# Reordering the first transfers of an eight-core encoder layer: x ahead of constants, vectors and folded tables

## Chip, cores and metric

The kernel runs on the 8 cores of one Trainium2 chip, each with its own program launch and no traffic between cores. Every core computes the outputs of 32 of the 256 tokens. The time is device microseconds of the slowest core, lower being better. A profile is one execution recorded by the hardware profiler.

## What is computed

One layer of an encoder on 256 tokens of width 2048, all in float32. Cut to what matters here:

```python
h = layer_norm(x, ln_emb_g, ln_emb_b)
z = h @ w_in + b_in            # 13 thousand columns: q, k, v, gates, low-rank decays
y_a = neighbourhood_attention(na_q, na_k, na_v, na_rpb) @ w_proj_a
la = log_sigmoid(gk_lr @ gk_up + gk_bias) / 16        # forward and backward decays
o = gla_chunked(gq, gk, gv, la_f) + flipped backward pass
y_b = (rms_norm(o) * gla_norm_g * silu(g_out)) @ w_proj_b
merged = sigmoid(gate_a) * y_a + sigmoid(gate_b) * y_b
h = layer_norm(2**0.25 * h + merged @ w_out, ln_a_g, ln_a_b)
ple = (p @ w_ple) * sigmoid(h @ w_ple_gate)
y_c = peer(h, peer_wq, sub_keys, peer_u, peer_v)      # 128 gathered experts per token
out = layer_norm(2**0.25 * h + y_c + ple, ln_b_g, ln_b_b)
```

## The kernel before

Each core streams all the weights of the layer once through a ring in SBUF of nine slots (RING = 9), one tile of 128 partitions by 2048 float32 (1 MB) per slot. The order of the tiles is the list STREAM, 181 positions, written out by a planner. It begins gq 0, gq 1, rank 0, gq 2, up 0, gq 3, gq 4, gq 5, up 1 (positions 0 to 8), then gq 6, gq 7 and nq 0. "gq" and "nq" are queries, "rank" the low-rank decay projection (half a tile) and "up" its expansion (128 KB). Later come tiles that all tokens need ("heavy": gk, nk, nv) between tiles that only the core's own tokens need ("light"), then the output projections and at the end two times 32 gathers of expert rows, which GpSimd issues.

SyncE (block `sp`, lines 333 to 353) issues every transfer but these gathers, three small loads and the keys, one after the other in one queue. For a position of 9 or more it first waits until TensorE has used the tile nine positions before (tile_used, counted by TensorE after each tile). Ahead of the tiles it issues: the first 256 columns of the constants, which hold the identity and the group matrix (128 KB, line 333); the table of vectors, which holds gains, shifts and biases per feature (28.5 KB, line 334); x in four transfers of 512 KB, two for each block of 128 tokens (line 338); and four transfers of folded tables, each four rows of 6 KB (line 341). The rest of the constants (728 KB) goes just ahead of up 0 (line 344).

The beginning on the other engines: VectorE takes the statistics of the first block of x when its two halves have landed (x_landed), ScalarE normalises that block (L770) and VectorE the second one (L922). TensorE waits for

```python
pe.wait_ge(ident_landed, 32)      # constants and vectors, 16 each
```

then transposes 32 tiles of x (L400). ScalarE (L776) and VectorE (L928) copy them to h_features with gain and shift out of the vectors. Before its first product with weights TensorE waits for

```python
pe.wait_ge(feat_act, 4)
pe.wait_ge(feat_dve, 4)
pe.wait_ge(fold_landed, 16 * 4)   # all four transfers of folded tables
pe.wait_ge(consts_set, 1)
```

A light tile's product begins with a small matmul that puts its bias, a folded table, into PSUM (`spread`). All of TensorE's matmuls but the transposes of x show as line 384, that of a helper. After position 2 TensorE goes through the tiles in order; ScalarE and VectorE take the low-rank result, compute the log decays and hand them back.

Of the kernel before, what the change touches and what calls it, by code (L numbers as in the profile page):

```python
# [29 lines left out]
FOLD = P // OWN  # L30
# [89 lines left out]
K_SAME = K_GROUP + P  # L120
# [29 lines left out]
def encoder_layer(nc, x_in, consts, vectors, folded, na_bias, w_in, w_rank, decay_up,  # L150
# [4 lines left out]
    with ExitStack() as ctx:  # L155
        def sb(name, cols, dt=F32):
            return ctx.enter_context(nc.sbuf_tensor(name, [P, cols], dt))

        def sem(name):
            return ctx.enter_context(nc.semaphore(name))  # L160

        ring = sb("weight_ring", RING * TILE)
        const = sb("constants", K_COLS)
        vec = sb("vector_table", V_COLS)
        fold = sb("folded_tables", 3 * FW)
# [90 lines left out]
        def slot(pos, a=0, b=TILE, p0=0, p1=P):  # L256
            s = pos % RING * TILE
            return ring[p0:p1, s + a:s + b]
# [4 lines left out]
        ident_landed, fold_landed, tables_landed, own_landed, keys_landed = (sem(n) for n in (  # L263
            "ident_landed", "folded_landed", "tables_landed", "own_landed", "keys_landed"))
# [54 lines left out]
        @block.sync  # L319
        def _(sp):  # L320
            def source(m, k):

                whole = {"pa": w_proj_a, "pb": w_proj_b, "wo": w_out, "wq": peer_wq, "pg": w_ple_gate, "ple": w_ple}
                if m in whole:
                    return slot(AT[m, k]), whole[m][k * P:(k + 1) * P, :]
                if m in IN_AT:
                    return slot(AT[m, k]), w_in[IN_AT[m] + k]
                if m == "rank":
                    return slot(AT[m, k], 0, KC * 64), w_rank

                return slot(AT[m, k], 0, GLA_K, 32 * k, 32 * (k + 1)), decay_up[k]

            sp.dma_start(const[:, 0:K_SAME], consts[:, 0:K_SAME]).then_inc(ident_landed, 16)
            sp.dma_start(vec[:], vectors).then_inc(ident_landed, 16)
            for tt in range(BLOCKS):
                for half in range(2):
                    a = tt * D + half * (D // 2)
                    sp.dma_start(xn[:, a:a + D // 2],
                                 x_in[2 * tt + half]).then_inc(x_landed[2 * tt + half], 16)
            for r in range(4):  # L340
                sp.dma_start(fold[32 * r:32 * r + FOLD, :], folded[r]).then_inc(fold_landed, 16)
            for pos, (m, k) in enumerate(STREAM):
                if (m, k) == ("up", 0):
                    sp.dma_start(const[:, K_SAME:K_COLS], consts[:, K_SAME:K_COLS]).then_inc(tables_landed, 16)
                if pos >= RING:

                    sp.wait_ge(tile_used, pos - RING + 1)
                dst, src = source(m, k)
                sp.dma_start(dst, src).then_inc(landed[pos % RING], 16)

            sp.wait_ge(out_ready, 1)
            sp.dma_start(out, tmp[:]).then_inc(out_stored, 16)
            sp.wait_ge(out_stored, 16)
# [953 lines left out]
```

## Time and profile before

| | us |
|---|---|
| median of 3 runs | 789.39 (788.96 to 789.61) |
| the profiled execution | 789.17 |
| its span on the slowest core (core 0) | 787.2 |
| span on the other cores | 783.3 to 787.2 |
| TensorE matmuls busy | 511.2 (65%) |
| VectorE, ScalarE, GpSimd busy | 145.4, 64.4, 98.9 |
| bytes moved per core | 259.73 MB, mean 330 GB/s |
| chain that ended last | DMA 59%, TensorE 26%, GpSimd 7% |

The span runs from the first to the last instruction of a core. The chain is followed back from the last instruction, at each step to what released it. In rows, PE is TensorE, DVE VectorE, ACT ScalarE, POOL GpSimd, SPq the queue of SyncE. The DMA share is the mean busy share of the core's 16 DMA engines.

### The profile page before, as it was taken

What the parts mean: (1) busy time and instruction counts of PE and PEld (TensorE: products, weight loads), DVE (VectorE), ACT (ScalarE), POOL (GpSimd) and SP (SyncE); (2) the same over time, 40 slices, a digit from 0 to 9 for tenths busy, and PEclk for the clock granted to TensorE, in tenths of its full rate; (3) what the DMA queues carried; (4) which work ended last, traced back from release to release, by engine and by line L of the source; (5) the groups of instructions that cost most, each with busy time, mean ns of one, the idle gap of its engine ahead of it and who ended that gap; (6) DMA issues with size and microseconds to landing.
All of it is one profiled execution on the core that took longest, in us unless ns stands there. A gap on an engine that the chain in (4) does not pass through costs nothing.

```text
span 787.2 us, 6519 instructions; the slowest of 8 cores (783.3 to 787.2 us)
## 1 busy us (share of the span) xinstructions
PE 511.2 (65%) x2874; PEld 236.3 (30%) x2874; DVE 145.4 (18%) x241; ACT 64.4 (8%) x114; POOL 98.9 (13%) x71
## 2 busy tenths in 40 slices
PE   2899999877998887677965556665421000156664
PEld 2446555555675664453501001110000000000000
DVE  4212000003120010001000001007106997500001
ACT  2152111000020110011000001001000000000000
POOL 0000000000000000000000000000114889422210
PEclk9968989988899879998566556656555555555555
DMA  8999999999999999999999999999996999999994
GB/s 268 335 343 341 338 339 346 335 341 336 346 342 341 330 335 339 348 336 333 345 341 338 333 338 344 341 342 336 335 320 250 316 341 339 344 332 340 335 346 174
DMA packets 36555, 259.73 MB, mean 330 GB/s; under 512 B 4240, under 2 KB 4368, under 8 KB 5424
## 3 DMA queue, kind: packets, MB, share of 16 engines
q1 hardware_dynamic: 27056, 190.81, 71.5%
q0 software_dynamic: 9472, 68.52, 25.5%
q8 instruction: 22, 0.36, 0.2%
q14 instruction: 5, 0.04, 0.0%
HBM read 259.05 MB, written 0.26 MB: 329 GB/s over the span
## 4 chain that ended last, share of the span: by engine, by line
DMA 59%; PE 26%; POOL 7%; ACT 3%; DVE 2%; issue 2%; SPq 0%; POOLq 0%; DVEq 0%; ACTq 0%
PE psum L384 26%; DMA weight_ring<-w_in 18%; DMA weight_ring<-peer_v,expert_index 13%; POOL weight_ring L376 7%; DMA weight_ring<-w_out 7%; DMA weight_ring<-peer_wq 7%; DMA weight_ring<-w_ple 5%; DMA weight_ring<-w_ple_gate 3%; DMA weight_ring<-w_proj_b 3%; DMA weight_ring<-w_proj_a 2%; DMA x_normed<-x_in 1%; DVE decay_logs L936 1%; DVE decay_logs L941 1%; PE psum L400 1%; ACT decays L789 0%
## 5 line engine op out<-in xcount | busy, mean ns | idle before, releaser
L384 PE MATMUL psum<-h_features,weight_ring 128*128 128x160 f32 (+2 forms) x800 | 156.6, 361 | 18.4 <-DMA weight_ring<-w_in 18.4
L384 PEld LDWEIGHTS psum<-h_features,weight_ring 128*128 128x128 f32 (+1 forms) x800 | 139.4, 211 | 46.9 <-DMA weight_ring<-w_in 24.5
L384 PE MATMUL psum<-weight_ring,expert_weight_sel 128*32 128x512 f32 x256 | 61.0, 1046 | 121.9 <-DMA weight_ring<-peer_v,expert_index 121.9
L384 PE MATMUL psum<-weight_ring,transposed_a 128*32 128x512 f32 x384 | 76.3, 897 | 51.2 <-DMA weight_ring<-w_ple_gate 30.6
L376 POOL DMA_INDIRECT weight_ring<-peer_u,expert_index x32 | 57.8, 1806 | 365.3 <-PE psum L384 355.6
L384 PE MATMUL psum<-weight_ring,h_features 128*32 128x512 f32 (+1 forms) x640 | 71.2, 565 | 7.5 <-DMA weight_ring<-w_in 7.5
L1173 DVE SCALAR_TENSOR_TENSOR weight_ring<-weight_ring,x_normed 128x2048 f32<-128x2048 f32 x32 | 72.0, 2288 | 9.7 <-DMA weight_ring<-peer_u,expert_index 9.7
L384 PEld LDWEIGHTS psum<-weight_ring,expert_weight_sel 128*32 128x32 f32 x256 | 6.5, 139 | 176.5 <-issue 89.7
L376 POOL DMA_INDIRECT weight_ring<-peer_v,expert_index x32 | 39.1, 1222 | 58.5 <-PE psum L384 50.9
L384 PEld LDWEIGHTS psum<-weight_ring,transposed_a 128*32 128x32 f32 x384 | 10.1, 132 | 106.9 <-DMA weight_ring<-w_ple_gate 51.8
L384 PE MATMUL psum<-weight_ring,transposed_b 128*32 128x512 f32 x128 | 28.9, 1002 | 19.7 <-DMA weight_ring<-w_out 19.0
L384 PEld LDWEIGHTS psum<-weight_ring,h_features 128*32 128x32 f32 x640 | 17.7, 117 | 44.5 <-issue 27.5
L364 POOL DMA_DIRECT2D x_normed<-keys x1 | 0.5, 538 | 176.7 <-PE psum L384 176.7
L384 PE MATMUL psum<-constants,decay_logs 128*128 128x288 f32 x64 | 21.5, 462 | 0.5 <-DVE decay_logs L941 0.5
L384 PE MATMUL psum<-weight_ring,na_out_t 128*32 128x512 f32 x64 | 14.4, 988 | 11.2 <-DMA weight_ring<-w_proj_a 11.2
L384 PE MATMUL psum<-weight_ring,decays 128*32 128x512 f32 x128 | 17.3, 631 | 6.5 <-DMA weight_ring<-w_in 6.5
L959 DVE TENSOR_SCALAR keys_by_feature<-psum,vector_table 128x160 f32<-128x160 f32 (+1 forms) x12 | 4.2, 410 | 90.9 <-PE psum L384 90.9
L1180 DVE SCALAR_TENSOR_TENSOR folded_sum<-residual,psum 128x512 f32<-128x512 f32 x1 | 0.7, 686 | 97.7 <-PE psum L384 97.7
L384 PEld LDWEIGHTS psum<-weight_ring,transposed_b 128*32 128x32 f32 x128 | 3.3, 136 | 44.0 <-DMA weight_ring<-w_out 42.5
L384 PEld LDWEIGHTS psum<-constants,decay_logs 128*128 128x128 f32 x64 | 12.0, 204 | 12.2 <-issue 8.9
L400 PE MATMUL psum<-constants,x_normed 128*128 128x128 f32 x32 | 5.3, 345 | 14.5 <-ACT x_normed L770 14.5
L869 ACT ACTIVATE folded_tmp<-folded_sum,small 128x512 f32<-128x512 f32 x2 | 1.4, 722 | 148.3 <-DVE small L1075 148.3
(169 smaller groups left out, 254.0 us busy)
## 6 DMA issues: line engine op xcount, KB each, us to landing
weight_ring<-w_in SPq DMA_DIRECT2D x104, 1024.0 KB, 21.7
weight_ring<-w_proj_b SPq DMA_DIRECT2D x16, 1024.0 KB, 25.5
weight_ring<-w_out SPq DMA_DIRECT2D x16, 1024.0 KB, 26.8
weight_ring<-peer_wq SPq DMA_DIRECT2D x16, 1024.0 KB, 26.5
weight_ring<-w_ple_gate SPq DMA_DIRECT2D x16, 1024.0 KB, 27.2
weight_ring<-w_proj_a SPq DMA_DIRECT2D x8, 1024.0 KB, 19.6
x_normed<-x_in SPq DMA_DIRECT2D x4, 512.0 KB, 6.9
weight_ring<-w_ple SPq DMA_DIRECT2D x2, 1024.0 KB, 40.2
```

The source lines that it names most:

```text
L364: pool.dma_start(key_t, keys).then_inc(keys_landed, 16)
L376: pool.indirect_dma_start(out=slot(GATHERS + n), out_offset=None, in_=peer_u if n < SLOTS else peer_v, in_offset=bass.IndirectOffsetOnAxis ...
L384: return pe.matmul(dst, lhs, rhs, start=start, stop=stop, skip_group_check=True)
L400: ins = pe.transpose(bank(c // 2, c % 2 * T + tt * P, c % 2 * T + (tt + 1) * P), xn[:, a:a + P], ident)
L869: act.activation(tmp[:], cur[:], ACT.Square, bias=small[:, 1:2], accum_out=small[:, 2:3]).then_inc(ln_square, 1)
L936: dve.tensor_scalar(logs[:, d * half:(d + 1) * half], ps[:, 0:half], 0.0, None, ALU.min).then_inc(z_min, 1)
L941: dve.tensor_tensor(v, v, logs_abs[:, d * half:(d + 1) * half], ALU.subtract).then_inc(logs_ready, 1)
L959: ins = dve.tensor_scalar(dst[:, fb * step:fb * step + tokens], bank(fb // 2, o, o + tokens), column(at + fb), None, ALU.add)
L1173: dve.scalar_tensor_tensor(out=slot(pos), in0=slot(pos), scalar=1.0, in1=rows, op0=ALU.mult, op1=ALU.mult, accum_out=hidden[:, g:g + 1]).t ...
L1180: ins = dve.scalar_tensor_tensor(out=cur[:], in0=rest[:], scalar=1.0, in1=bank(LIGHT_BANK["y"]), op0=ALU.mult, op1=ALU.add, accum_out=smal ...
```

## The change

The four transfers of x go first. The identity follows them, then the first weight tile. The vectors go behind position 0, and the four folded tables one each behind positions 2, 3, 4 and 5, that is ahead of positions 3 to 6. Sizes, semaphores, waits and everything on the other engines stay as they are.

```diff
-            sp.dma_start(const[:, 0:K_SAME], consts[:, 0:K_SAME]).then_inc(ident_landed, 16)
-            sp.dma_start(vec[:], vectors).then_inc(ident_landed, 16)
             for tt in range(BLOCKS):
                 for half in range(2):
                     a = tt * D + half * (D // 2)
                     sp.dma_start(xn[:, a:a + D // 2],
                                  x_in[2 * tt + half]).then_inc(x_landed[2 * tt + half], 16)
-            for r in range(4):
-                sp.dma_start(fold[32 * r:32 * r + FOLD, :], folded[r]).then_inc(fold_landed, 16)
+            sp.dma_start(const[:, 0:K_SAME], consts[:, 0:K_SAME]).then_inc(ident_landed, 16)
             for pos, (m, k) in enumerate(STREAM):
+                if pos == 1:
+                    sp.dma_start(vec[:], vectors).then_inc(ident_landed, 16)
+                if 3 <= pos <= 6:
+                    r = pos - 3
+                    sp.dma_start(fold[32 * r:32 * r + FOLD, :], folded[r]).then_inc(fold_landed, 16)
                 if (m, k) == ("up", 0):
```

## Rows read from the trace of the kernel before

**Rows 1.** The cores: span, mean granted clock of TensorE.

```profile
core 0: 787.2 us, clock 0.708
core 1: 787.2 us, clock 0.699
core 2: 784.9 us, clock 0.711
core 3: 784.8 us, clock 0.711
core 4: 784.1 us, clock 0.704
core 5: 783.3 us, clock 0.705
```

**Rows 2.** The page, busy tenths of the DMA engines in 40 equal slices.

```profile
DMA  8999999999999999999999999999996999999994
```

**Rows 3.** Windows, core 0: stretch, length, engines' busy us (instructions), TensorE clock, DMA.

```profile
core 0: us, PE busy (x) PEld busy (x) DVE busy (x) ACT busy (x) POOL busy (x), PEclk, DMA share, GB/s
...
0.80:1.60 0.80, 0.00 (x0) 0.00 (x0) 0.17 (x2) 0.00 (x0) 0.00 (x0) 1.00 0.00 0
...
2.00:4.00 2.00, 0.00 (x0) 0.00 (x0) 0.00 (x0) 0.00 (x0) 0.00 (x0) 1.00 0.69 132
...
14.00:18.00 4.00, 3.47 (x17) 3.50 (x18) 2.41 (x5) 0.68 (x2) 0.00 (x0) 1.00 1.01 414
...
64.00:136.00 72.00, 71.52 (x394) 43.10 (x394) 2.06 (x10) 10.06 (x21) 0.00 (x0) 0.92 1.00 341
136.00:345.00 209.00, 173.45 (x1136) 118.24 (x1128) 21.04 (x46) 15.06 (x41) 0.54 (x1) 0.88 1.00 340
```

**Rows 4.** The chain that ended last, core 0: start us, us, what.

```profile
2.12 6.46 DMA x_normed<-x_in
...
14.53 4.03 PE psum L400 x20
...
18.64 3.76 ACT h_features L776 x8
...
22.47 14.23 PE psum L384 x90
```

**Rows 5.** Timeline of SyncE's queue, core 0: constants, x, gq 0, up 0, gq 3, gq 4, position 38.

```profile
0.75 0.37 SPq L333 DMA_DIRECT2D constants<-consts  x1
...
1.65 1.85 SPq L338 DMA_DIRECT2D x_normed<-x_in  x4
...
5.30 0.88 SPq L349 DMA_DIRECT2D weight_ring<-w_in  x2
...
8.12 0.71 SPq L349 DMA_DIRECT2D weight_ring<-decay_up  x1
...
8.87 1.77 SPq L349 DMA_DIRECT2D weight_ring<-w_in  x3
...
9.40 0.46 SPq L349 DMA_DIRECT2D weight_ring<-w_in  x1
...
120.20 0.33 SPq L349 DMA_DIRECT2D weight_ring<-w_in  x1
```

**Rows 6.** Issues to landing, us last: constants, gq 0, up 0, gq 3, gq 4.

```profile
constants<-consts SPq DMA_DIRECT2D x1, 128.0 KB, 2.1
...
weight_ring<-w_in SPq DMA_DIRECT2D x1, 1024.0 KB, 11.3
...
weight_ring<-decay_up SPq DMA_DIRECT2D x1, 128.0 KB, 19.3
...
weight_ring<-w_in SPq DMA_DIRECT2D x1, 1024.0 KB, 20.9
...
weight_ring<-w_in SPq DMA_DIRECT2D x1, 1024.0 KB, 23.2
```

**Rows 7.** Line 349 from 20 to 140 us, 40 tiles each: core 0, core 1.

```profile
DMA to landing us min/median/max: 9.7/16.8/22.2
...
DMA to landing us min/median/max: 12.0/18.5/25.0
```

## Prediction

> **What bounds the kernel.** I read the spans of the cores first, then stretches of the slowest core, the chain of waits up to the first weight tile, the transfers that SyncE issues, and what each needs to land. Core 0 is the slowest at 787.2 us [rows 1]; the execution's own time is 789.17 us, so 1.97 us lie outside the span, and I leave them as they are. The sum is made against 789.17, which is 0.22 under the median shown (789.39). 0.2% of that median is 1.58 us, about what a measurement of this kernel can tell from no change: faster means below 787.8, slower above 791.0.
>
> From 20 us on the 16 DMA engines are busy nine tenths or more of every slice but the last and one near 600 us, where the gathers of the experts begin [rows 2]; from 64 to 345 us they move 340 to 341 GB/s [rows 3]. From 64 to 136 us TensorE is busy too (71.52 of 72 us) [rows 3], but it is fed by the same full stream. So the end is set by when the stream of transfers starts, and by any gap in it. A compute engine that is late costs time only if it lets the stream run dry: the ring has nine slots, and a slot is refilled when TensorE has used it.
>
> The start is a chain of its own. The first block of x lands at 8.58 us (2.12 + 6.46), statistics and normalisation follow, TensorE's transposes begin at 14.53, the eight copies to h_features run from 18.64 to 22.40, and the first matmul of the weight stream starts at 22.47 [rows 4]. Nothing on this chain waits for a constant, the vectors or the folded tables.
>
> **Part 1: x is issued first.** No byte moves between 0.80 and 1.60 us, though the first transfer is issued at 0.75 [rows 3, 5], so the stream starts about 0.85 us after its first issue. x is issued at 1.65 now and would be at 0.75: 0.90 us earlier. But the constants (128 KB) and the vectors (28.5 KB by their size, 0.16 MB together) still have to move, only later. At 341 GB/s they take 0.47 us. Gain of the stream: 0.90 - 0.47 = 0.43, taken as **-0.4 us**. Bounds: -0.9 if these small packets cost nothing where they go, 0 if they cost as much as they hold up now. The number of issues is unchanged, 20 before SyncE waits for its first free slot; it waits there in any case, so issue time is hidden.
>
> **Part 2: the vectors behind the first weight tile.** TensorE waits for ident_landed at 32, so for constants and vectors, before the first transpose. The vectors are now queued behind x, the identity and gq 0. That tile lands at 5.30 + 11.3 = 16.6 us [rows 5, 6]; less 0.4, the wait ends at about 16.2. The normalised x would be ready at 14.53 - 0.90 = 13.6. So the transposes start 1.7 us later than now, not 0.9 earlier, and h_features is done near 24.1. This costs nothing only because part 3 waits longer; with that cover gone it would be 1.7 us of TensorE, which the ring (below) would hide.
>
> **Part 3: the folded tables between tiles 3 to 6.** The main step. TensorE waits for all four folded transfers (fold_landed at 64) before its first weight matmul, since the first bias comes from them. Now they are issued ahead of every weight tile. The fourth goes behind position 5 (gq 3). No row gives the landing of a folded table, so I bound it by its neighbours: up 0, one tile further ahead, lands at 8.12 + 19.3 = 27.4; gq 3, directly ahead, at 8.87 + 20.9 = 29.8; gq 4, directly behind, at 9.40 + 23.2 = 32.6 [rows 5, 6]. Landings follow the order of issue, so I take gq 3: 29.8 - 0.4 = **29.4 us**. TensorE's weight stream starts at 29.4 instead of 22.47, **6.9 us late** (4.5 to 9.7). Queued behind that wait on TensorE are the rank and decay products and every tile; ScalarE and VectorE wait for those. All of it shifts by 6.9, as do the refills of the ring.
>
> A rule of the Trainium skill speaks here ("DMA: Bandwidth & Descriptors", section "Queues, rings and completion order"): each DMA engine takes the descriptors of a queue in ring order, and a copy may run on fewer than 16 engines and complete without the rest. By it the four-row table waits only for gq 3's share on its own engines, so it could land before the whole tile does, and the lateness would be somewhat under the 6.9 that the rows give. No row of the kernel before shows that landing.
>
> **What the lateness costs the stream.** Between 20 and 140 us the tile that landed soonest after its issue took 9.7 us on core 0, where it is the one issued at 120.20, and 12.0 on core 1 [rows 5, 7]. A tile of 1.05 MB takes 3.1 us at 341 GB/s, so at that issue 9.7 - 3.1 = 6.6 us of older transfers stood ahead of it on core 0. If the refill comes 6.9 us later, while what stands ahead ends 0.4 earlier, the stream is dry for 6.9 + 0.4 - 6.6 = 0.7 us, plus the time from issue until bytes flow. That is at least 0.85 us (above) and at most the 2.1 us in which the first, lone transfer landed [rows 6]. Gap on core 0: **1.55 to 2.8 us**. After one such gap the next refills have it in hand, so it is paid once. On core 1, 12.0 - 3.1 = 8.9 stand ahead against 7.3, 1.6 to spare: a gap of 0.5 at most.
>
> Undiluted, core 0 would end at -0.4 + 1.55 to 2.8 = +1.15 to +2.4. But the cores end in pairs: 0 and 1 at 787.2 both, 2 and 3 at 784.9 and 784.8, 4 and 5 at 784.1 and 783.3 [rows 1]; and a stretch of core 0 reached 414 GB/s where the mean is 341 [rows 3]. This reads as two cores that share a source which is short, each able to take more while the other rests. Then core 1 moves 414 during core 0's gap, the pair loses (682 - 414)/682 = 0.39 of it, 0.6 to 1.1 us, and both end at -0.4 + 0.6 to 1.1 = +0.2 to +0.7. I take **+0.45: 789.17 + 0.45 = 789.6 us**.
>
> The Trainium skill says the same of the memory ("HBM Reference", section "Specifications (TRN2)"): the two cores of a domain share 716 GB/s, and one alone reaches about 425. By those figures the loss would be (716 - 425)/716 = 0.41 of the gap, an estimate from that page, and the sum +0.25 to +0.75.
>
> **Rivals.**
> *The gap counts in full* (slower side). The place is the refill that is issued at 120.20 now. If core 1 can't use what core 0 leaves, because it is itself short of queued tiles then, the end is +1.15 to +2.4, in the middle 791.0. It decides once the undiluted gap exceeds 2.2 us. For it: core 1 has little to spare at the same place. Against: the paired ends.
> *No gap.* The last table lands nearer 27.4 than 29.8, or TensorE's clock is higher in this stretch and the reserve larger. Then only the earlier start is left: 789.17 - 0.4 = 788.8. For it: the reserve of core 1 is already 2.3 us larger than core 0's. Against: landings in order of issue.
> *TensorE's lateness comes through in more places.* Tables landing near gq 4 (32.6) make it 9.7 late, 2.8 more than the sum, with gaps of 4.4 to 5.6 us on core 0 and 2.1 to 3.3 on core 1. What both lose at once is paid in full, the rest at 0.39, less 0.4: 791.8 to 793.0. If nothing at all were absorbed it would be +6.9, 796.1. Against: TensorE has 35 us of slack from 136 to 345 (173.45 of 209 busy) [rows 3].
> *The change does more than it seems.* The slow first microseconds vanish with the small packets ahead of x gone: full rate from 1.6 us instead of some 132 GB/s between 2 and 4 [rows 3] would give at most 0.9 + 1.2 = 2.1 us: 787.1, and only if no gap follows.
>
> **Chances.** Shared gap, 789.4 to 789.9: 0.42. In full, around 791.0: 0.26, of which I count 0.12 within 0.2% and 0.14 slower. No gap: 0.18. More lateness: 0.09. A better start: 0.05. So faster 0.05, same 0.42 + 0.12 + 0.18 = 0.72, slower 0.14 + 0.09 = 0.23. The range runs from the case without a gap, less 0.2, to near the top of the gap in full (791.6) and 0.2 above it: 788.6 to 791.8.
>
> **What the profile afterwards would show.** VectorE's first statistics start 0.9 us earlier. The transposes start near 16 us, released by a transfer and not by ScalarE. The first weight matmul starts near 29.4, released by the folded tables or idle until then. Every refill of the ring up to 120 us comes some 6.9 us later. The soonest landing between 20 and 140 us falls from 9.7 to about 4 to 6 us, with a dip of the DMA share near 127 us and nowhere else. After 200 us all waits look as before, shifted by the difference of the ends. I am wrong if TensorE starts its weight stream before 27 us, if the DMA share stays at 1.00 although it starts at 29, or if a later stage changes by itself.

## The result and the profile after

The changed kernel is slower: 794.08 us median (792.78 to 802.88, 11 runs) against 789.11 (786.68 to 789.79, 11 runs) for the kernel before on the same chip. The ratio is 1.0079 (95% interval 1.0052 to 1.0106), which is +6.2 us; the medians differ by 4.97 us. The forecast was 789.6 us with a range to 791.8, so the result lies outside the range and on the side that had a chance of 0.23. The profiled execution took 803.33 us, above the timed median, with a lower clock on cores 4 to 7 (0.65 to 0.67, core 0 0.694), so its stages are read on cores 0 and 1, and beside the second profile of the same kernel below ("again").

Line numbers of the changed kernel are 2 higher: 351 issues a weight tile (349 before), 386 is the matmul helper (384).

**The start.** VectorE's first statistics and the transposes on core 0, changed kernel (timeline: start us, us, what, [idle before <- released by]):

```profile
4.73 1.29 DVE L911 BATCH_NORM_STATS2 norm_stats<-x_normed 128x6 f32<-128x512 f32 x2 [3.71 <-DMA x_normed<-x_in]
...
15.26 5.35 PE L402 MATMUL psum<-constants,x_normed 128*128 128x128 f32 x32 [15.26 <-DMA vector_table<-vectors]
...
30.94 1.19 PE L386 MATMUL psum<-folded_tables,constants 4*128 4x256 f32 x2 [10.33 <-DMA folded_tables<-folded]
32.06 3.64 PE L386 MATMUL psum<-weight_ring,h_features 128*32 128x256 f32 x32
35.63 7.15 PE L386 MATMUL psum<-h_features,weight_ring 128*64 128x256 f32 x32
```

And the same three weight groups in the kernel before:

```profile
22.47 0.67 PE L384 MATMUL psum<-folded_tables,constants 4*128 4x256 f32 x2 [2.62 <-ACT h_features L776]
23.07 1.93 PE L384 MATMUL psum<-weight_ring,h_features 128*32 128x256 f32 x32
24.93 7.12 PE L384 MATMUL psum<-h_features,weight_ring 128*64 128x256 f32 x32
```

x is there 2 us sooner (the second half landed at 8.58 before [rows 4]; its statistics now start at 6.62). That gain ends at the transposes, which now wait for the vectors, and TensorE then stands idle for 10.33 us until the folded tables land. The chain of waits gives their landing on core 0, 8.82 + 21.88 = 30.70, where the chain before ran through h_features [rows 4]:

```profile
8.82 21.88 DMA folded_tables<-folded
30.70 0.25 issue
30.94 17.76 PE psum L386 x90
```

The first weight matmul starts 8.5 us late (30.4 to 31.1 on the eight cores; 22.3 to 23.8 before). The lateness then grows: the first biases take 1.19 us instead of 0.67 and the next 32 matmuls 3.64 instead of 1.93, because after the idle time the granted clock is lower (0.62 from 24 to 30 us, a mix of its two levels of 1.2 and 2.4 GHz, and 0.53 from 31 to 36 us, near the lower one; rows below). In the kernel before, the clock was 1.00 when these matmuls ran. The third group, the product with the rank matrix, takes 7.1 us in both.

**Where the time goes.** Windows of core 0, changed kernel (columns as in [rows 3]):

```profile
24.00:30.00 6.00, 0.00 (x0) 0.00 (x0) 0.00 (x0) 0.00 (x0) 0.00 (x0) 0.62 1.02 331
...
31.00:36.00 5.00, 5.00 (x36) 2.09 (x37) 0.00 (x0) 0.00 (x0) 0.00 (x0) 0.53 0.78 236
...
30.00:60.00 30.00, 29.06 (x170) 12.90 (x174) 4.42 (x2) 2.35 (x2) 0.00 (x0) 0.73 0.87 276
...
42.00:44.00 2.00, 2.00 (x21) 0.95 (x20) 0.00 (x0) 0.47 (x1) 0.00 (x0) 1.00 0.47 107
...
60.00:110.00 50.00, 50.00 (x303) 31.03 (x296) 4.65 (x3) 17.52 (x19) 1.30 (x2) 0.88 1.00 340
```

Its partner, core 1:

```profile
30.00:60.00 30.00, 28.92 (x166) 12.90 (x170) 4.30 (x2) 2.35 (x2) 0.00 (x0) 0.73 0.85 281
...
42.00:44.00 2.00, 2.00 (x19) 1.06 (x21) 0.00 (x0) 0.47 (x1) 0.00 (x0) 1.00 0.29 115
```

Core 0 in the kernel before:

```profile
24.00:30.00 6.00, 6.00 (x44) 3.60 (x37) 0.00 (x0) 0.00 (x0) 0.00 (x0) 1.00 1.01 329
30.00:60.00 30.00, 28.43 (x177) 13.65 (x176) 4.61 (x3) 12.54 (x9) 1.30 (x2) 0.77 1.00 345
42.00:44.00 2.00, 2.00 (x4) 0.90 (x3) 0.00 (x0) 0.00 (x0) 0.00 (x0) 0.50 0.96 344
```

Between 30 and 60 us the stream moves 276 GB/s instead of 345, and TensorE's busy time in that stretch shows nothing of it (29.06 us against 28.43). From 60 to 110 us the rate is that of before again (340 GB/s in both). Over the eight cores the means are 276 and 343 GB/s. The bytes that are missing are 30 us x (343 - 276) / 343 = 5.9 us of stream, for 5 to 6 us of time. Counted from the packets of the two traces, cores 0 and 1 are 5.5 and 5.4 us of stream behind the kernel before at 60 us, and still 4.2 and 5.3 at 400 us. The page's 40 slices of the slowest core (core 7) show it in the third, 40 to 60 us (9 before [rows 2]):

```profile
DMA  9979988999999999999999999999998999999995
```

The two 8s behind it, from 100 to 140 us, are a second dip, of that execution alone. Core 7 from 110 to 150 us:

```profile
110.00:150.00 40.00, 40.00 (x179) 24.28 (x178) 1.60 (x9) 4.82 (x10) 0.00 (x0) 0.81 0.80 263
```

Cores 2 to 7 moved 263 to 308 GB/s there, core 0 a full 341; in the second profile of the same kernel all eight moved 330 to 336, as much as that chip gives. On core 7 the missing bytes are 40 us x (342 - 263) / 342 = 9.2 us of stream, about the 9.25 us by which 803.33 lies above the median. The late start is not needed for such a dip: in x_first (below), which starts on time, cores 2, 3, 6 and 7 moved 291 to 300 GB/s there at a granted clock of 0.81. That execution took 790.48 us, so missing bytes are not always paid in full.

Cut finer, 30 to 60 us in 40 slices of 0.75 us, core 0, first the changed kernel:

```profile
DMA  9998749299898896409599999909598996989999
```

then the kernel before:

```profile
DMA  9899989999999899899989999999998999999999
```

The dips lie from 33 to 36, from 41 to 45, and near 50 and 51 us, each around a refill for which the ring had to wait for TensorE.

**Why the ring runs dry here.** The first refills on core 0, changed kernel (queue of SyncE: start us, us):

```profile
34.05 0.33 SPq L351 DMA_DIRECT2D weight_ring<-w_in  x1
...
35.76 0.33 SPq L351 DMA_DIRECT2D weight_ring<-w_in  x1
...
42.81 0.33 SPq L351 DMA_DIRECT2D weight_ring<-w_in  x1
```

and in the kernel before:

```profile
24.20 0.33 SPq L349 DMA_DIRECT2D weight_ring<-w_in  x1
...
25.07 0.33 SPq L349 DMA_DIRECT2D weight_ring<-w_in  x1
...
32.09 0.33 SPq L349 DMA_DIRECT2D weight_ring<-w_in  x1
```

The 8.5 us of the start have become 9.8 at the first refill and 10.7 at the second and third. They reach 14.1 at the eighth (53.53 against 39.47 us), since the 56 matmuls from 43.71 us on take 9.8 us instead of 6.5, at a granted clock of 0.59 from 47 to 54 us (1.00 from 33 to 40 us before). At the ninth they are 10.4. From the second to the third lie 7 us, because TensorE works on the rank product and frees no slot. Two tiles are 6.2 us of stream, so nothing is left to move before the third comes. The issues of the first and the third refill, changed kernel (last number: us from issue to landing):

```profile
weight_ring<-w_in SPq DMA_DIRECT2D x1, 1024.0 KB, 4.9
...
weight_ring<-w_in SPq DMA_DIRECT2D x1, 1024.0 KB, 4.7
```

and in the kernel before:

```profile
weight_ring<-w_in SPq DMA_DIRECT2D x1, 1024.0 KB, 16.0
...
weight_ring<-w_in SPq DMA_DIRECT2D x1, 1024.0 KB, 13.4
```

A tile that lands 4.7 us after its issue had next to nothing ahead of it, since 3.1 us are its own. What the landing alone hides is that the 16 DMA engines finish a tile at different times. The trace has each engine's signal: of the last transfer of the first fill, core 0 of the changed kernel, the first engine was done at 33.56 us and the last at 36.65. When the first refill was issued at 34.05, the last landing of that fill was still 2.6 us away, but some engines already had nothing to do. In the kernel before, the first engine was done with the second refill at 40.15, the last at 43.00, against an issue of the third at 32.09. The reserve at this place was 8.1 us by the first engine and 10.9 by the last, and the lateness there is 10.7.

### The profile page after: what moved, and what is told of

It is laid out like the page before. It is cut to its first block, busy times and chain, and to the rows that moved or that the text cites. A ratio compares the mean times of both kernels' runs of the same rounds, so it can differ in the third digit from the quotient of the medians.

```text
span 801.4 us, 6519 instructions; the slowest of 8 cores (786.3 to 801.4 us)
## 1 busy us (share of the span) xinstructions
PE 546.2 (68%) x2874; PEld 253.0 (32%) x2874; DVE 145.5 (18%) x241; ACT 64.5 (8%) x114; POOL 91.5 (11%) x71
## 3 DMA queue, kind: packets, MB, share of 16 engines
q0 software_dynamic: 9472, 68.52, 25.2%
## 4 chain that ended last, share of the span: by engine, by line
DMA 56%; PE 33%; POOL 4%; DVE 2%; ACT 2%; issue 1%; SPq 1%; POOLq 0%; DVEq 0%; ACTq 0%
PE psum L386 33%; DMA weight_ring<-peer_v,expert_index 13%; DMA weight_ring<-w_in 11%; DMA weight_ring<-peer_wq 6%; DMA weight_ring<-w_out 6%; DMA weight_ring<-w_ple 5%; POOL weight_ring L378 4%; DMA weight_ring<-w_ple_gate 3%; DMA weight_ring<-peer_u,expert_index 3%; DMA weight_ring<-w_proj_b 3%; DMA folded_tables<-folded 3%; DMA weight_ring<-w_proj_a 3%; DVE weight_ring L1175 1%; DVE decay_logs L943 1%; ACT decays L795 0%
## 5 line engine op out<-in xcount | busy, mean ns | idle before, releaser
L386 PE MATMUL psum<-h_features,weight_ring 128*128 128x160 f32 (+2 forms) x800 | 170.5, 383 | 12.8 <-DMA weight_ring<-w_in 12.8
L386 PEld LDWEIGHTS psum<-h_features,weight_ring 128*128 128x128 f32 (+1 forms) x800 | 149.8, 226 | 46.0 <-DMA weight_ring<-w_in 17.9
L386 PE MATMUL psum<-weight_ring,transposed_a 128*32 128x512 f32 x384 | 78.3, 925 | 45.5 <-DMA weight_ring<-w_ple_gate 28.6
L386 PE MATMUL psum<-weight_ring,h_features 128*32 128x512 f32 (+1 forms) x640 | 79.3, 627 | 1.9 <-DMA weight_ring<-w_in 1.9
L1175 DVE SCALAR_TENSOR_TENSOR weight_ring<-weight_ring,x_normed 128x2048 f32<-128x2048 f32 x32 | 72.0, 2288 | 10.7 <-DMA weight_ring<-peer_u,expert_index 10.6
L386 PE MATMUL psum<-weight_ring,transposed_b 128*32 128x512 f32 x128 | 30.7, 1060 | 15.6 <-DMA weight_ring<-w_out 14.9
L378 POOL DMA_INDIRECT weight_ring<-peer_v,expert_index x32 | 32.0, 1000 | 64.8 <-PE psum L386 49.5
L386 PE MATMUL psum<-constants,decay_logs 128*128 128x288 f32 x64 | 23.2, 493 | 0.8 <-DVE decay_logs L943 0.8
L386 PE MATMUL psum<-folded_tables,constants 4*128 4x512 f32 (+1 forms) x20 | 9.4, 873 | 9.6 <-DMA folded_tables<-folded 9.6
## 6 DMA issues: line engine op xcount, KB each, us to landing
weight_ring<-peer_wq SPq DMA_DIRECT2D x16, 1024.0 KB, 25.7
```

Of the source, the lines that this page charges most:

```text
L378: pool.indirect_dma_start(out=slot(GATHERS + n), out_offset=None, in_=peer_u if n < SLOTS else peer_v, in_offset=bass.IndirectOffsetOnAxis ...
L386: return pe.matmul(dst, lhs, rhs, start=start, stop=stop, skip_group_check=True)
L1175: dve.scalar_tensor_tensor(out=slot(pos), in0=slot(pos), scalar=1.0, in1=rows, op0=ALU.mult, op1=ALU.mult, accum_out=hidden[:, g:g + 1]).t ...
```

## The experiments

All ratios are to the kernel before on the same chip, and "dry" is 30 us x (full rate - rate) / full rate between 30 and 60 us, from means over the eight cores of one execution. The full rate is 343 GB/s, and 333 on chips whose runs of the kernel before took 799 to 800 us. There the kernel before has no trace; 333 is the mean of q_early and fold_front below, which sets their own dry time to 0, and they move the same 333 from 60 to 110 us.

**The loss again, and without moving a transfer.** The changed kernel once more ("again"), and the order of the kernel before with one wait added on TensorE:

```
             pe.wait_ge(fold_landed, 16 * 4)
+            pe.wait_ge(landed[5], 16)
             pe.wait_ge(consts_set, 1)
```

*again:* 

> The changed kernel itself once more, as the measure for the others of this set. Theory A (TensorE's late start leaves the ring without enough issued tiles, so the stream runs dry between about 34 and 60 us): 793 to 796 us, first weight matmul at 30 to 31 us, and on a core whose granted clock is not far below that of the others the bytes moved by 60 us are 1.5 to 2 MB fewer than before. Rival B (small transfers between large ones make the stream itself slower): the same time. Rival C (an idle TensorE gets a lower granted clock for long, and that costs): the same time, with a lower mean clock than before.

*wait_gq3:* 

> The kernel before, its transfers in the old order, with one wait more: TensorE starts its weight stream only when the tile at position 5 (gq 3) has landed, which was at 29.8 us on core 0. Theory A: the whole loss comes with no transfer moved, 793 to 796 us, dips of the DMA share between 34 and 60 us. Rival B: the order of the transfers is the old one, so 789 to 790. Rival C: 793 to 796 as A, but then without dry stretches and with a lower clock.

Measured: again 803.29 against 798.88, 1.0059 (1.004 to 1.0077); wait_gq3 803.33, 1.0084 (1.0048 to 1.012). Core 0 of again, first weight matmul and the window:

```profile
31.64 1.19 PE L386 MATMUL psum<-folded_tables,constants 4*128 4x256 f32 x2 [9.93 <-DMA folded_tables<-folded]
...
30.00:60.00 30.00, 28.36 (x162) 12.93 (x166) 3.77 (x2) 2.35 (x2) 0.00 (x0) 0.73 0.86 270
```

and of wait_gq3:

```profile
31.09 1.19 PE L384 MATMUL psum<-folded_tables,constants 4*128 4x256 f32 x2 [9.62 <-DMA weight_ring<-w_in]
...
30.00:60.00 30.00, 28.91 (x170) 13.12 (x174) 4.36 (x2) 2.35 (x2) 0.00 (x0) 0.73 0.88 276
```

No transfer of wait_gq3 is moved; only TensorE starts as late as in the changed kernel. It loses as much. So the loss comes from the late start of TensorE and not from the new order of the transfers.

**The order without the late start.** In fold_front the four folded transfers go back ahead of the tiles, the rest stays changed:

```
             sp.dma_start(const[:, 0:K_SAME], consts[:, 0:K_SAME]).then_inc(ident_landed, 16)
+            for r in range(4):
+                sp.dma_start(fold[32 * r:32 * r + FOLD, :], folded[r]).then_inc(fold_landed, 16)
...
-                if 3 <= pos <= 6:
-                    r = pos - 3
-                    sp.dma_start(fold[32 * r:32 * r + FOLD, :], folded[r]).then_inc(fold_landed, 16)
```

In q_early only the one table with the first biases goes ahead, with a semaphore of its own, and the other three stay between the tiles:

```
+            sp.dma_start(fold[32:32 + FOLD, :], folded[1]).then_inc(q_landed, 16)
...
-                if 3 <= pos <= 6:
+                if 3 <= pos <= 6 and pos != 4:
...
-            pe.wait_ge(fold_landed, 16 * 4)
+            pe.wait_ge(q_landed, 16)
...
+                    if m == "gg":
+                        pe.wait_ge(fold_landed, 16 * 3)
```

In two_early all four stay one by one between the tiles, two positions sooner:

```
-                if 3 <= pos <= 6:
-                    r = pos - 3
+                if 1 <= pos <= 4:
+                    r = pos - 1
```

*fold_front:* 

> The changed kernel with the four folded tables back ahead of the first tile (behind the identity); x stays first, the vectors stay behind the first tile. Theory A: TensorE starts its weight stream at 23 to 24 us, held only by the vectors, the stream does not run dry, 788.5 to 789.5 us. Rival B: the vectors are still a small transfer between large ones, but 28 KB only; 789 to 790. Rival C: as A.

*q_early:* 

> The changed kernel, but the one folded transfer that holds the biases of the first two light products goes ahead of the tiles with a semaphore of its own, TensorE's first wait is for it alone, and the wait for the other three, which stay between the tiles, is moved to the first tile that needs one (gg 0, position 21). Theory A: TensorE is on time, 788.5 to 789.5 us. Rival B: three of four small transfers are still between large ones, 792 to 795. Rival C: as A.

*two_early:* 

> The changed kernel with the four folded tables two positions earlier, ahead of positions 1 to 4, so that the last one stands behind gq 2 (position 3), which landed at 23.7 us on core 0 before. Everything else as changed. Theory A: TensorE starts its weight stream at 24 to 26 us, no more than 3 us late, which the runs with the tables in front (2 us late, no loss) show to be covered: within 0.15% of before, no dry stretch from 30 to 60 us. Rival B (small transfers between tiles): 0.4 to 0.8% slower.

Measured: fold_front 799.46 us, 1.0009 (0.9995 to 1.0024); q_early 799.37, 1.0004 (0.9987 to 1.0021); two_early 800.26, 1.0006 (0.9989 to 1.0024). First weight matmul of core 0 and the window, fold_front:

```profile
25.48 0.74 PE L385 MATMUL psum<-folded_tables,constants 4*128 4x256 f32 x2 [2.05 <-ACT h_features L777]
...
30.00:60.00 30.00, 28.44 (x178) 12.66 (x175) 4.58 (x2) 7.92 (x6) 0.00 (x0) 0.77 1.00 335
```

and two_early:

```profile
25.55 0.73 PE L386 MATMUL psum<-folded_tables,constants 4*128 4x256 f32 x2 [4.31 <-DMA folded_tables<-folded]
...
30.00:60.00 30.00, 28.43 (x178) 12.68 (x176) 4.58 (x2) 7.86 (x6) 0.00 (x0) 0.78 1.01 330
```

All three keep x first and the vectors behind gq 0, and all three are the same as before. So that part of the change costs nothing that these intervals (up to 0.24%) can tell, and two places in the queue decide over the folded tables. A start 3 us late leaves the stream full.

**x alone first.** The kernel before with its constants and vectors moved behind x, ahead of the folded tables:

```
-            sp.dma_start(const[:, 0:K_SAME], consts[:, 0:K_SAME]).then_inc(ident_landed, 16)
-            sp.dma_start(vec[:], vectors).then_inc(ident_landed, 16)
             for tt in range(BLOCKS):
...
+            sp.dma_start(const[:, 0:K_SAME], consts[:, 0:K_SAME]).then_inc(ident_landed, 16)
+            sp.dma_start(vec[:], vectors).then_inc(ident_landed, 16)
             for r in range(4):
```

*x_first:* 

> The kernel before with x alone moved to the front; the identity, the vectors and the folded tables follow it, all ahead of the first tile. It prices the first term of the forecast by itself: -0.4 us (-0.05%) by that term, bounds -0.9 to 0. Theory A: TensorE starts its weight stream at about 22 us, no dry stretch, 0 to -0.1%. If small transfers early in the queue cost more than late ones, up to -0.25%.

Measured: 789.84 against 788.82, 0.9997 (0.9982 to 1.0013). The means over eight cores from 0 to 20 us are 269.8 GB/s here and 260.5 for wait_up0, which has the old order and ran on the same chip. That is 9.3 x 20 us = 0.19 MB, 0.5 us of stream. The gain is there in the bytes and too small to be seen in the end time.

**How late is too late.** A wait for the transfer one place further ahead, in the kernel before; 40 or 20 matmuls that do nothing useful (identity times h_features into a bank of psum not yet in use), in the changed kernel ahead of the wait for the tables; and a ring of ten slots instead of nine in the changed kernel:

```
+            pe.wait_ge(landed[4], 16)
...
+            pe.wait_ge(feat_act, 1)
+            pe.wait_ge(feat_dve, 1)
+            for _ in range(40):
+                mm(bank(0, 0, T), ident, h_t[:, 0:T], True, True)
...
-RING = 9
+RING = 10
```

*wait_up0:* 

> The kernel before in its old order, with TensorE's weight stream held until the tile at position 4 (up 0) has landed, 27.4 us on core 0 before, 2.4 us earlier than gq 3. Theory A: about 5 us late where gq 3 made it 8 to 9, the ring covers more of it, 0.2 to 0.5% slower than before. Rival C: as with gq 3, 0.6 to 0.8%, since TensorE's idle time is nearly as long.

*ring10:* 

> The changed kernel with ten slots in the ring where there were nine, so that the tile at position 9 is issued without a wait. Theory A: 1 MB more, 3.1 us of the stream, stands issued while TensorE is late; of some 5.5 us of dry stream about 3 go, and the loss falls to 0.2 to 0.4%. Rival B (the order of the transfers) and C (the clock): the loss stays at 0.6 to 0.8%.

*warm_wait:* 

> The changed kernel with 40 extra matmuls of TensorE (128 columns of the identity by 256, results overwritten and unused) after the transposes of x, so that it is busy through most of the wait for the folded tables. Theory A with a part for the clock: the weight stream still starts at 30 to 32 us, but the granted clock stays at 1.00 from 24 to 40 us, the lateness of the refills stays at 7 to 9 us where it grew to 10 to 14, and the loss falls from 0.6 or 0.8% to about 0.3 to 0.5%. If the clock has no part: 0.6 to 0.8% above before, as the changed kernel. Rival C (the clock alone): no loss.

*warm_short* (20 instead of 40): 

> As the run with 40 extra matmuls in the wait, which took 17.5 us and made TensorE start its weight stream at 37 to 39 us, but with 20 of them, 8.7 us at the same pace, so that they end about when the folded tables land (30 to 31 us). Theory A with a part for the clock: granted clock 1.00 from 24 to 50 us, refills 8 to 9 us late and no more, 0.3 to 0.5% slower than before. If the clock has no part: 0.6 to 0.8%. Rival C (the clock alone makes the loss): 0 to 0.1%.

First weight matmul of core 0 and the window, wait_up0:

```profile
28.59 1.19 PE L384 MATMUL psum<-folded_tables,constants 4*128 4x256 f32 x2 [7.08 <-DMA weight_ring<-decay_up]
...
30.00:60.00 30.00, 30.00 (x194) 13.34 (x190) 4.58 (x2) 4.50 (x4) 0.00 (x0) 0.76 0.93 302
```

warm_wait, where the extra matmuls took 17.5 us instead of the some 9 that were meant, so that it delays the start further:

```profile
21.91 17.50 PE L386 MATMUL psum<-h_features,constants 128*128 128x256 f32 x80
...
30.00:60.00 30.00, 28.43 (x187) 17.79 (x186) 2.29 (x1) 2.35 (x2) 0.00 (x0) 1.00 0.63 226
```

warm_short, which has the duration that was meant:

```profile
21.83 8.80 PE L386 MATMUL psum<-h_features,constants 128*128 128x256 f32 x40
31.96 0.67 PE L386 MATMUL psum<-folded_tables,constants 4*128 4x256 f32 x2 [1.33 <-DMA folded_tables<-folded]
...
30.00:60.00 30.00, 28.67 (x181) 12.72 (x180) 4.58 (x2) 3.39 (x3) 0.00 (x0) 0.80 0.89 302
```

All runs in order of TensorE's first weight matmul (means of the eight cores; the time by the medians):

| kernel | first weight matmul, us | 30 to 60 us, GB/s | dry, us | time, us | ratio (95%) |
|---|---|---|---|---|---|
| x_first | 21.5 | 342 | 0.1 | +1.0 | 0.9997 (0.9982 to 1.0013) |
| q_early | 24.2 | 334 | 0 | +0.5 | 1.0004 (0.9987 to 1.0021) |
| fold_front | 25.2 | 333 | 0 | +0.6 | 1.0009 (0.9995 to 1.0024) |
| two_early | 25.7 | 332 | 0.1 | +0.3 | 1.0006 (0.9989 to 1.0024) |
| wait_up0 | 28.4 | 310 | 2.9 | +1.0 | 1.0026 (1.0004 to 1.0049) |
| changed | 30.8 | 276 | 5.9 | +5.0 | 1.0079 (1.0052 to 1.0106) |
| ring10 | 30.9 | 313 | 2.6 | +2.9 | 1.0043 (1.0014 to 1.0071) |
| wait_gq3 | 31.2 | 281 | 4.7 | +4.5 | 1.0084 (1.0048 to 1.012) |
| again | 31.6 | 270 | 5.7 | +4.4 | 1.0059 (1.004 to 1.0077) |
| warm_short | 31.7 | 294 | 3.5 | +5.6 | 1.0082 (1.005 to 1.0114) |
| warm_wait | 38.5 | 232 | 9.7 | +12.4 | 1.0167 (1.0119 to 1.0216) |

The time is that of the middle execution and the ratio another average, so the two can differ by more than a microsecond (x_first: +1.0 us, but a ratio below 1).

The kernel before starts at 22.9. Up to 3 us of lateness cost nothing that can be measured, 5.5 us cost a quarter of a per cent, 8 to 9 us 0.6 to 0.8, and 15 us 1.7. One more slot, 3.1 us of stream, halves what is dry and, by the middle values, what is lost, with the start as late as in the changed kernel; the intervals of the two times overlap.

warm_short was made to separate the clock from the idle time. TensorE was busy from 21.83 to 30.63 us, and its granted clock was 1.00 from 20 to 30 us, so the first biases took 0.67 us instead of 1.19. The third refill of core 0 came 9.5 us later than in the kernel before, in again 12.2. The dry time was 3.5 us, against 5.7 (again) and 4.7 (wait_gq3) for starts at the same time. So the clock's part in the dry bytes is a quarter to two fifths, from one execution of each. The times of warm_short lie apart: the profiled execution took 801.29 us, 1.1 above the median of before, another 801.83, the other four 805.8 to 810.0. What the clock gives back in time is therefore not shown.

This spread goes with the late start. In 17 of the 62 executions of the kernels that start 5 us late or more, one pair of cores (0 and 1, 2 and 3, and so on) ended 5.3 to 11.2 us after the other three; of the 93 of the kernel before in these experiments and the 72 of its variants that start within 3 us, none. In warm_short it is four of six, in warm_wait three of six (805.5 to 807.4 us, the other three 796.2 to 796.9), and why is open.

**Can the new order and a tenth slot be used?** x first, constants, vectors and the folded tables ahead of the tiles, with ten slots, beside the kernel before with ten:

```
-RING = 9
+RING = 10
```

*x_first_ring10:* 

> x alone first, everything else ahead of the tiles as before, and ten ring slots. A candidate to beat both kernels: the stream starts some 0.4 us earlier, and one more tile stands issued where a core with a lower granted clock ran short between 110 and 150 us. Theory A: 0 to -0.3% against before.

*before_ring10:* 

> The kernel before with ten ring slots and nothing else. It tells what the slot does by itself, without TensorE being late. Theory A: the stream of before does not run dry on most cores, so 0 to -0.2%.

Measured: 799.42 us, 0.9989 (0.9975 to 1.0002), and 799.35, 0.9993 (0.9981 to 1.0004). Neither is faster by more than can be told. In the order of before the stream does not run dry (334 GB/s from 30 to 60 us), so a tenth slot has nothing to cover.

## Why the prediction was wrong

The forecast was wrong by 4.5 us. Its chain of causes was the one that was seen (tables late, TensorE late, refills late, stream dry). What failed is the gap of the last step, with the constant lateness and the sharing that went into it.

*Part 1, -0.4 us.* Right in the bytes: the changed kernel moved a mean of 271 GB/s up to 20 us against 263, 0.5 us of stream, and x_first gives the same difference. The rival of a better start was right about the first microseconds (348 GB/s from 2 to 4 us on core 0, 132 before [rows 3]), but by 20 us little of it was left (273 against 270 on core 0).

*Part 2, nothing.* Right. The transposes start at 15.26 (forecast: near 16; 0.7 us later than before and not 1.7), released by the vectors, and fold_front, which keeps this part, is the same as before.

*Part 3, start at 29.4 us.* Right in kind, and within the bounds: 30.4 to 31.1. The last table lands at 30.70 on core 0, behind gq 3, whose engines are done between 27.07 and 30.15. The Trainium skill's rule of ring order ("DMA: Bandwidth & Descriptors", section "Queues, rings and completion order") left room for the table to land ahead of the whole tile. The trace agrees with the rule: the table has four signals, and three of them (29.18, 29.44 and 29.70) came before the tile's last. The fourth came 0.55 us after it, so the table as a whole was not sooner. But the lateness was taken as a constant 6.9 us. It was 8.5 at the start, 10.7 at the second and third refill and 14.1 at the eighth. The growth to 10.7 is that of the first biases and the 32 matmuls behind them at a lower granted clock (4.83 us instead of 2.60 in all), and the rest that of the 56 matmuls above (3.3 us).

*The gap, 1.55 to 2.8 us on core 0, "paid once".* This is the step that failed. The term measured 5.9 us as a mean over the cores (6.0 on core 0), in several dips. Three things in it were wrong, beside the lateness that it took over from part 3. First, the reserve of 6.6 us was read at position 38, the soonest landing between 20 and 140 us; the first refills, which landed 13.4 us or more after their issue, looked safer. There the rank product holds TensorE for 7.1 us while only two tiles are issued, and lateness there was 10.7 us against a reserve of 8.1. Second, the reserve was reckoned by the landing of the whole tile, so by the slowest of 16 engines; the first engine was done about 3 us sooner (40.15 and 43.00). Third, "After one such gap the next refills have it in hand": they don't, as the next stretch without a free slot comes before the queue has filled up again. wait_up0 shows what these and the growing lateness make together: its start was only 5.5 us late, less than 6.6, and it was dry for 2.9 us. At position 38, where the refill came 7.6 us later than before, no gap was seen on core 0 (341 GB/s from 110 to 150 us); the cores that had one near there had it in one execution of two, at a clock of 0.81 to 0.91. The landing minimum of core 0 from 20 to 140 us fell to 4.7 us as forecast (4 to 6), but at 42.81 us, not at 120. So the term had the right sign and the wrong place.

*The partner takes it up, 0.39 of the gap.* Failed too, though the rate that it assumed (414 GB/s) is there. In wait_up0, core 5 was all but dry from 42 to 46 us and its partner, core 4, was not; first core 4, which moved 348 in the kernel before, then core 5:

```profile
42.00:46.00 4.00, 4.00 (x42) 1.82 (x44) 1.68 (x1) 0.00 (x0) 0.00 (x0) 1.00 1.00 397
...
42.00:46.00 4.00, 4.00 (x27) 1.82 (x26) 0.00 (x0) 0.47 (x1) 0.00 (x0) 1.00 0.44 70
```

So core 4 moved more while its partner was short. But in the changed kernel cores 0 and 1 have the same program and are late by nearly the same amount, so their dry stretches overlap: DMA shares of 0.47 and 0.29 from 42 to 44 us, 107 and 115 GB/s. Where they do not, core 0 took up a part (414 GB/s from 45 to 47 us, core 1 176). From 30 to 60 us both together still lost 30 us x (689 - 557) / 689 = 5.7 us, as much as a core alone. Nor does a pair end together, as the forecast had it: in wait_up0 core 4 ended at 783.8 us and core 5 at 788.2. In the profiled execution core 0 did end sooner than before (786.3 against 787.2 us), although it was 5.5 us of stream behind at 60 us. It moved 338 GB/s from 400 to 600 us where it moved 332 before, while its partner ended later:

```profile
core 0: 786.3 us, clock 0.694
core 1: 790.4 us, clock 0.703
```

The slowest core decides the time, so this helps nothing [rows 1].

*The rivals.* "More places" (791.8 to 793.0, chance 0.09) is what happened, though not by its condition (tables landing near 32.6; they landed at 30.70) and with a price that was still too low: it counted gaps of up to 5.6 us on core 0 but 3.3 on core 1, and gave part of them back. "In full" was right that the partner covers next to nothing, and had the place and size wrong. "No gap" falls by the table above. That nothing is absorbed (+6.9) was not reached: +4.97 for 8.5 us.

*What the profile was to show.* Right: x, the transposes, the first weight matmul released by the folded tables, and the minimum landing. Wrong: "a dip of the DMA share near 127 us and nowhere else" (the dips lie from 33 to 51 us), and the refills 6.9 us later (9.8 to 14.1 up to 54 us, 7.6 at position 38).

What stays open is why one pair of cores ends late in some executions of the late kernels, and whether a higher clock after the wait would give any time back.

## What to carry to other kernels

When a consumer starts late behind a ring, the reserve is to be read at every refill and by the engine that is done first, above all around the instruction that holds a slot longest; the ring must cover the lateness plus that hold. Small transfers that the first compute step needs belong ahead of the large tiles of the same queue: two positions sooner made the difference between +0.8% and no change. Cores that run the same program are dry in much the same stretches, so what a neighbour could take up covers little.

## What the runs showed of the hardware

- One 1 MB tile is not done at one time: its 16 engines finished 1.5 to 4 us apart in the kernel before (core 0 up to 60 us; gq 0: 15.09 to 16.58, second refill: 40.15 to 43.00). In the changed kernel the two tiles issued into an empty queue spread over 0.4 us (38.57 to 38.92 and 47.14 to 47.55).
- A folded table of 24 KB sends four signals where a 1 MB tile sends 16. The last table landed 0.49 to 0.61 us after the whole tile ahead of it on all eight cores (core 0: 30.70 and 30.15 us). It need not: on core 6 the first table landed at 20.46 us, the tile ahead of it at 20.81.
- A core moved 397 and 414 GB/s over 2 to 4 us while its partner was short of transfers (wait_up0, core 4 from 42 to 46 us; changed kernel, core 0 from 45 to 47 us).
- After 10.33 us of idle TensorE the same 32 matmuls took 3.64 us instead of 1.93, with a granted clock of 0.62 from 24 to 30 us and 0.53 from 31 to 36.
